# Where the squares of the seventh norm are summed: eight means on PE, or a running sum on POOL and one mean

**Profile.** One profiled execution on the slowest core, in us unless ns is written; L12 is line 12 of the kernel. 1 busy time (PEld: TensorE's weight loads), 2 busy tenths in 40 slices (PEclk: granted clock), 3 DMA queues, 4 the chain that ended last, 5 costly groups with the idle time before them and its releaser, 6 DMA issues.

```text
span 3301.3 us, 44691 instructions
## 1 busy us (share of the span) xinstructions
PE 3133.8 (95%) x15149; PEld 2503.4 (76%) x15149; DVE 2168.8 (66%) x2721; ACT 1330.0 (40%) x1772; POOL 998.0 (30%) x493
## 2 busy tenths in 40 slices
PE   6999998888997899999969999999999999999998
PEld 5668776565785788888858888888688888888877
DVE  7788977886545899999866775633654155144366
ACT  4345434667223788888740465101411010001142
POOL 2224332000342011111114433345144344344432
PEclk8999999999998899999989999999999999999999
DMA  7223221330343999999961222233211111111312
GB/s 261 71 64 90 64 70 45 116 116 26 98 146 115 384 382 378 380 385 380 336 234 51 76 77 77 78 111 113 81 45 46 50 49 46 51 45 51 108 39 70
DMA packets 351444, 446.17 MB, mean 135 GB/s; under 512 B 32942, under 2 KB 235612, under 8 KB 351332
## 3 DMA queue, kind: packets, MB, share of 16 engines
q1 hardware_dynamic: 336532, 410.05, 36.5%
q10 hardware_dynamic: 5440, 17.86, 1.7%
q0 software_dynamic: 9360, 16.80, 1.3%
HBM read 397.40 MB, written 58.75 MB: 138 GB/s over the span
## 4 chain that ended last, share of the span: by engine, by line
PE 57%; DVE 4%; SPq 3%; DMA 1%; issue 1%; ACT 1%; DVEq 0%; ACTq 0%; POOLq 0%
PE acc L430 14%; PE acc L432 14%; PE acc L431 14%; PE acc L2029 3%; PE acc L2031 3%; PE acc L2030 3%; PE acc L2050 1%; PE acc L2049 1%; PE acc L2048 1%; SPq L1932 1%; SPq L1933 1%; SPq L1936 1%; PE XX L2020 1%; DVE Al L709 0%; DMA mraw<-in_exp_w 0%
## 5 line engine op out<-in xcount | busy, mean ns | idle before, releaser
L430 PE MATMUL acc<-Ah,whi 128*128 128x512 f32 x2208 | 872.5, 395 | 7.6 <-DVE Al L718 3.2
L403 POOL TENSOR_TENSOR whi<-wraw,one 128x1024 fp32r<-128x1024 f32 (+1 forms) x199 | 377.4, 1897 | 1632.0 <-PE acc L432 1303.1
L432 PE MATMUL acc<-Ah,wlo 128*128 128x512 f32 x2208 | 860.9, 390 | 0.0
L431 PE MATMUL acc<-Al,whi 128*128 128x512 f32 x2208 | 860.9, 390 | 0.0
L405 POOL TENSOR_TENSOR wlo<-wraw,whi 128x1024 fp32r<-128x1024 f32 (+1 forms) x199 | 518.4, 2605 | 15.6
L430 PEld LDWEIGHTS acc<-Ah,whi 128*128 128x128 f32 x2208 | 414.6, 188 | 114.2 <-issue 16.4
L431 PEld LDWEIGHTS acc<-Al,whi 128*128 128x128 f32 x2208 | 414.9, 188 | 89.5 <-issue 4.1
L432 PEld LDWEIGHTS acc<-Ah,wlo 128*128 128x128 f32 x2208 | 414.7, 188 | 88.0
L2142 DVE TENSOR_TENSOR mlo<-mraw,mhi 128x1024 fp32r<-128x1024 f32 x256 | 306.9, 1222 | 37.3 <-ACT mhi L2086 24.6
L2086 ACT ACTIVATE mhi<-mraw 128x1024 fp32r<-128x1024 f32 x256 | 267.9, 1062 | 72.8 <-PE acc L2031 51.4
L430 PE MATMUL acc<-Bh,whi 128*128 128x512 f32 x640 | 249.9, 391 | 0.0
(11 more groups left out here) (598 smaller groups left out, 5008.4 us busy)
## 6 DMA issues: line engine op xcount, KB each, us to landing
mraw<-in_exp_w SPq DMA_DIRECT2D x512, 256.0 KB, 6.4
mraw<-in_exp_w SPq DMA_DIRECT2D x128, 512.0 KB, 11.6
wraw<-in_w_in SPq DMA_DIRECT2D x72, 512.0 KB, 3.8
wraw<-in_w_up SPq DMA_DIRECT2D x46, 512.0 KB, 3.8
TT<-in_ada_w SPq DMA_DIRECT2D x32, 512.0 KB, 3.9
TT<-gates SPq DMA_DIRECT2D x32, 512.0 KB, 4.4
wraw<-in_w_down SPq DMA_DIRECT2D x24, 512.0 KB, 3.9
adaraw<-in_ada_w SPq DMA_DIRECT2D x16, 512.0 KB, 10.2
```

What stands on the lines that cost most here:

```text
L403: ch(pool.tensor_tensor(hi[:, r, 0:k, 0:m], wraw[:, r, 0:k, 0:m], one[:, 0:1].unsqueeze(2).broadcast_to([P, k, m]), ALU.mult))
L430: pe.matmul(o, hi[:, hr, j, 0:m], ih[:, k0 + j, cols], start=(j == 0), stop=False)
L431: pe.matmul(o, hi[:, hr, j, 0:m], il[:, k0 + j, cols], start=False, stop=False)
L432: last = pe.matmul(o, lo[:, hr, j, 0:m], ih[:, k0 + j, cols], start=False, stop=(j == k - 1))
```

**Starting point.**

| | us |
|---|---|
| median of three runs | 3303.26 (3301.67 to 3303.79) |
| span of the profiled execution | 3301.3 |
| PE busy | 3133.8 (95%) |
| DVE busy | 2168.8 (66%) |
| ACT busy | 1330.0 (40%) |
| POOL busy | 998.0 (30%) |

**Reference program.**

```
ple_gate = sigmoid(rms_norm(x, g_ple_gate) @ w_ple_gate)
ple      = rms_norm(p @ w_ple_proj, g_ple_post)
x        = x + ple_gate * ple
rms_norm(x, g) = x * rsqrt(mean(x * x, over features) + 1e-6) * g
```

**Modification.** The squares of the seventh norm are no longer given to PE one by one. POOL adds them up in SBUF, and PE makes one mean of the sum, after the first twelve matmuls of product 1 (the second last-gate product).

- ACT writes square 0 straight into the place of the sum, S7 = TT[:, 3, :], and the others by turns into TT[:, 1, :] and TT[:, 0, :]. Square m waits, from m = 3 on, for the add of square m - 2.
- POOL splits item `pleg` 0, then makes seven adds S7 = S7 + square j, each of which waits for square j, then splits item `pleg` 1, then the other six in the loop.
- PE's product 0 has no means in it. Product 1 has one, at j = 1, which waits for seven adds.
- ACT's root waits for that mean.

```diff
-        split_run(pool, N0["pleg"], 8)
+        split(pool, N0["pleg"], 0, landed[N0["pleg"]])
+        ch = chain(pool, "pool")
+        for j in range(1, KD):
+            pool.wait_ge(S("n7_sq"), j + 1)
+            ch(pool.tensor_tensor(S7, S7, TT[:, j % 2, :], ALU.add))
+            pool.sem_inc(S("n7_sum"), 1)
+        split(pool, N0["pleg"] + 1, 1, landed[N0["pleg"] + 1])
+        split_run(pool, N0["pleg"] + 2, 6)
...
-        def square_mean(j):
-            pe.wait_ge(S("n7_sq"), j + 1)
-            add_mean(pe, TT[:, j % 2, :], j == 0, j == KD - 1, "n7_sum")
+        def seventh_mean(j):
+            if j == 1:
+                pe.wait_ge(S("n7_sum"), KD - 1)
+                add_mean(pe, S7, True, True, "n7_mean")
...
-        product(pe, N0["pleg"], 0, Ah, Al, free=take(0), ready=(S("n7_lo"), 0), after=square_mean)
+        product(pe, N0["pleg"], 0, Ah, Al, free=take(0), ready=(S("n7_lo"), 0))
         for m in range(1, KD):
-            product(pe, N0["pleg"] + m, m % 2, Ah, Al, free=take(m % 2))
+            product(pe, N0["pleg"] + m, m % 2, Ah, Al, free=take(m % 2), after=seventh_mean if m == 1 else None)
...
-            if m >= 2:
-                act.wait_ge(S("n7_sum"), m - 1)
-            act.activation(TT[:, m % 2, :], C[:, m, :], ACT.Square).then_inc(S("n7_sq"), 1)
+            if m >= 3:
+                act.wait_ge(S("n7_sum"), m - 2)
+            act.activation(TT[:, m % 2, :] if m else S7, C[:, m, :], ACT.Square).then_inc(S("n7_sq"), 1)
...
-        root(act, "n7", R7, ("n7_sum", KD))
+        root(act, "n7", R7, ("n7_mean", 1))
```

More of the change, by code:

```diff
@@ L2955, in program @@
     R6, R7 = TT[:, 2, :], TT[:, 3, :]
+    S7 = TT[:, 3, :]
     S8, R8 = BG[:, 0, :], BG[:, 1, :]
```

**Outcome.** The kernel now needs 0.51% more time.

| | before | after |
|---|---|---|
| median, us | 3303.1 (3299.31 to 3303.79, five runs) | 3318.82 (3317.22 to 3323.29, five runs) |
| ratio | 1 | 1.0051 (95% interval 1.0039 to 1.0063) |
| span of the profiled execution | 3301.3 | 3317.1 |

The changed kernel is 15.7 us slower. The adds on POOL are L2970.

A forecast was written before the change was run, and what follows sets the result against it. Bound by DVE's loop over eight rows, then PE's products to the end. Late start 12.0, mean 1.72 and clock 1.6 sum to 15.3: span 3301.3 to 3316.6, plus 1.96 to the median, 3318.6 us; range 3311 to 3322.3.

The forecast's parts named there:

- The hold: DVE's loop in product 0: POOL's adds hold L3081, rounds take 5.72 instead of 3.88, row 7 ends 9.0 us late.
- The size of an add: POOL's seven adds: each takes 2.36 us, from the row of an in-place add of this shape.
- The held one's rest: DVE and POOL taking turns: after release a held DVE instruction needs 1.08 us, a held POOL one 2.23.
- The tail: After row 7: seventh add, then POOL's split taking turns with DVE's sums; product 1 starts 12.0 us late.
- The mean: The one mean left, which PE runs inside product 1, adds 1.72 us to PE's stream.
- The clock: PE's clock falls once behind the restart at product 1, 8 matmuls x 0.20 = 1.6 us; ends none and 3.2.
- PE's wait: Before product 1: PE idle about 7 us, from about 3210.4 to 3217.4, waiting for POOL.
- Rival 3: Eighth mean, behind product 2: one more hold of DVE's sums, 2.2 us, makes it late; sum 17.5, 3320.8 us; chance 0.11.
- Rival 1: DVE's loop: adds hold DVE half as long, a round loses 0.9; sum 9.7, 3313 us; chance 0.14.
- Rival 2: L3081 and L718 in product 0: adds do not hold DVE at all; +2.2, 3305.5 us; chance 0.05.

The follow-up runs named there:

- x1: The changed kernel with POOL waiting for each square and signalling but making no adds; 3307.16 us, ratio 1.0013 to the kernel before.
- x7: The changed kernel with two POOL memsets, which write the same tile but read nothing, in place of each add; 3307.51 us, ratio 1.0014.
- x2: The changed kernel with POOL's split of product 1's weights ahead of the seven adds instead of behind them; 3312.39 us, ratio 1.0028.
- x5: The changed kernel with the one mean moved from product 1 to the end of product 0, where PE waits; 3317.79 us, ratio 1.0044.
- x9: The changed kernel with unused filling means on PE in product 0, one after each of rows 0 to 6, two after row 7; 3318.06 us.
- x3: The changed kernel with ACT making each row's square ahead of its high part, so adds start earlier; 3313.81 us, ratio 1.0032.

**Why the prediction was right, and where it was off.**

- **The hold.** First add at 3174.34 and the held L3081 ending 2.03 late: the add starts at 3174.78 with the whole loop 0.44 later, and L3090 ends 2.06 late. Round 5.72: measured 5.7. L3081 of row 7 9.0 late: 9.01 (31.56 to 40.57). x1 and x7 take the adds' reads away and the hold goes; x2 moves it to other instructions.
- **The size of an add.** 2.36 taken from the earlier trace rows; measured 2.35 to 2.39 for six and 2.60 for the seventh, which DVE's L718 holds, as predicted. The estimate from GPSIMD Engine Reference, section 3.1, of the Trainium skill, 2.25, was a little low; the row of the trace was the better source.
- **The held one's rest.** 1.08 in the prediction, 1.08 or 1.09 after. The letter of the rule in "Who interferes with whom" (SBUF — State Buffer, the Trainium skill), by which the later one fully blocks, would give a sum of 16.9; here the trace differs from that reading, as the held L3090 needs 1.08 of its 1.22 after the release.
- **The tail.** Product 1 starts 12.08 late, predicted 12.0. L403 took 2.59 and L405 3.20 beside two sums that took 6.24 together: the turns, as predicted.
- **The mean.** 1.72 predicted, 1.73 in the chain; x5 removes it.
- **The clock.** 1.6 predicted as eight matmuls 0.20 slower each. The total was 1.62, but made differently: 1.33 of it is the clock, as six matmuls and not eight ran 0.43 apart, and 0.29 the start out of a wait, which the sum did not have (x9). That the two add up to the forecast is luck. x1, x3 and x7 lose 2.87, 1.57 and 1.96 to the clock (their lengths less 11.30), so the size is not a constant; the bounds of 0 to 3.2 hold all of them. That a fall comes behind the restart was right: in the wait the clock had risen again.
- **PE's wait, off.** I named about 7 us of idle time before product 1; it was 4.06. That step took product 0's last matmuls at the full clock, ending near 3210.4. They ran 0.43 apart and ended near 3213.8: the granted clock was 0.50 there already (3208.50 to 3213.50). I had said that a fall inside product 0 is hidden, and it was, but I left it out of this figure. The shorter wait moved nothing, since the weights came later still.
- **Rival 3, off by its slack.** I left 1.2 us of slack for the second chain through DVE's sums. They are held by both halves of the split of product 3 (three took 7.39 where they took 3.75 before), and the eighth mean waited 0.17 for them (PE's timeline of the changed kernel):

```profile
3243.23 1.98 PE L650 MATMUL Y<-BG,meanD 128*128 128x512 f32 x4 [0.17 <-DVEq L3124]
```

So the one hold more that rival 3 asked for did come, and cost DVE 1.4 beyond what its sums had lost before (7.39 - 3.75, less 4.67 - 2.49). It used up the slack and 0.17 more, not the 2.2 that the rival added to the sum; by its own terms that should have been 2.2 less the slack of 1.2, a sum of 16.3 instead of 17.5. The second chain came just due: the 0.17 shows at the eighth mean, and at the end of the span the table shows nothing of it.
- **Rival 1** fell in the changed kernel, where L3090 takes 3.05 to 3.27 and not 2.2. But its mechanism is real where the add starts earlier: x3 makes that case, with 2.10 to 2.27, and its 9.3 stands beside the 9.7 that the rival gave.
- **Rival 2** fell by the same rows. Its price, 2.2, would have been too low: x1, which has no adds and no holds by them, still lost 4.2, as the clock term was not in it.

The span was predicted at 3316.6 and came at 3317.1, 0.44 of it the later start of the loop; the median at 3318.6 and 3318.82. The median's closeness is luck in part, as the five runs lie between 3317.22 and 3323.29.

**What to carry to other kernels.**

An idle engine is not a free one: before work goes to POOL, look in the trace at what each of DVE's instructions there takes beside a POOL instruction of the same kind. Beside one that reads SBUF, count those with two operands in SBUF as whole turns for both. Then look at what the moved work stands ahead of in the new engine's queue; here it was the weights of the next product, and the last add and its split made the whole tail. If PE has to wait anyway, a matmul that is needed later belongs into that wait, since it costs nothing there and product 1 then ran at the full clock.

**What the runs showed of the hardware that I had not expected.**

- A memset of 128x1024 on POOL took 0.95 us and left DVE's two-operand add beside it at 1.22, where an add on POOL made it 3.06.
- With both engines always ready (x2) the turns are strict: five of POOL's adds take 3.11 to 3.36 instead of 2.36, and DVE's L718 3.15 and L3090 2.1 in the same rounds.
- PE's clock after a wait varies: after 4.06 idle in the changed kernel six matmuls ran 0.43 apart, after 4.89 in x7 nine did, after 2.93 in x1 all twelve and part of the mean, and in x3 the first two after 3.36 ran at the full clock and those after them 0.43 apart. After 2.26 (x5) and 1.35 (x9), with means in the wait, none did.
